# Seven gates of each layer's first mixer tile placed among the blocks ahead of it, in a two-layer decoder trunk on eight cores

### What does this kernel compute?

```python
for l in range(DEPTH):                                   # DEPTH = 2, D_MODEL = 1024
    h = rms_norm(x, norm1[l])
    x_pool, q, k, v, u_s, v_s, gates = jnp.split(h @ w_in[l], splits, axis=-1)
    y_a = pool_mixer(x_pool, w_pool[l], pool_scale[l]) @ w_proj_a[l]
    q = apply_rope(rms_norm(q, q_norm[l]), cos, sin)     # and k
    y_b = swa_attention(q, k, v, sinks[l]) @ w_proj_b[l] # window 128, blocks of 128
    y_c = spatial_gating(u_s, v_s, w_s[l], b_s[l], sgu_v_norm[l]) @ w_proj_c[l]
    g = jax.nn.sigmoid(gates).reshape(B, S, 3, D_MODEL)
    merged = g[:, :, 0] * y_a + g[:, :, 1] * y_b + g[:, :, 2] * y_c
    x = x + merged @ w_out[l]
    h = rms_norm(x, norm2[l])
    up = causal_dwconv(h @ w_up[l], conv_w[l], conv_b[l])
    gate, val = jnp.split(up, 2, axis=-1)
    x = x + (jax.nn.silu(gate) * val) @ w_down[l]
```

### Which lines change?

In layer 0, the first seven gates of tile 0 are issued among the blocks ahead of the tile; in layer 1, among the last blocks' outputs. ScalarE takes five of the seven tanh there, and two stay in the tile. Buffers `th` are numbered by `slot`, which shifts by one in layer 1, and ScalarE's wait for the last store (`d_fs[0]`) moves from the head of layer 1's tiles to ahead of the fifth tanh. At the junction, `u(1, 0)` goes behind a `down`, and on VectorE `rope_mul`, `rope_add` and a `mask` go ahead of a `down`.

```diff
+def slot(G):
+    return (G + G // (24 * NMT)) % 5
 # tensor_program, layer 0
     tm(0, 3, 0, 3)
+    gate(0, 0, 0, 0)
     pv(0, 1)
+    gate(0, 0, 0, 1)
     qk(0, 2, 0)
     qk(0, 2, 1)
+    gate(0, 0, 0, 2)
     fin(0, 1)
     tr(0, 3)
+    gate(0, 0, 1, 0)
     pv(0, 2)
     qk(0, 3, 0)
     qk(0, 3, 1)
+    gate(0, 0, 1, 1)
     fin(0, 2)
     norm(n_mix(0, 1), 0, 8, nextT())
+    gate(0, 0, 1, 2)
     pv(0, 3)
+    gate(0, 0, 2, 0)
     fin(0, 3)
     wp(0, 0)
 # the tiles' loop, the same for all seven (ScalarE: for five)
-            gate(l, tau, 0, 0)
+            if tau:
+                gate(l, tau, 0, 0)
...
 # tensor_program, the junction
                 qk(1, 2, 0)
+                down(l, f, 4, 11, NJ)
                 u(1, 0)
-                down(l, f, 4, 11, NJ)
...
                 fin(1, 1)
+                gate(1, 0, 0, 0)
                 pv(1, 3)
+                gate(1, 0, 0, 1)
                 fin(1, 2)
+                gate(1, 0, 0, 2)
                 fin(1, 3)
+                gate(1, 0, 1, 0)
+                gate(1, 0, 1, 1)
+                gate(1, 0, 1, 2)
                 wp(1, 0)
+                gate(1, 0, 2, 0)
 # scalar_program, layer 0
     tm_v(0, 3)
+    gate(0, 0, 0, 0)
     exp(0, 2, 0)
     exp(0, 2, 1)
+    gate(0, 0, 0, 1)
     fin(0, 1)
     tr(0, 3)
     squares(n_mix(0, 1), 0, 4)
+    gate(0, 0, 0, 2)
+    gate(0, 0, 1, 0)
     exp(0, 3, 0)
     exp(0, 3, 1)
     squares(n_mix(0, 1), 4, 8)
+    gate(0, 0, 1, 1)
     fin(0, 2)
     rsqrt(n_mix(0, 1))
 # scalar_program, the junction
-        if l == 1:
-            a.wait_ge(m.d_fs[0], 16 * ((8 * NFT - 1) // 3 + 1))
...
             fin(1, 1)
+            gate(1, 0, 0, 0)
             fin(1, 2)
+            gate(1, 0, 0, 1)
+            gate(1, 0, 0, 2)
             fin(1, 3)
+            gate(1, 0, 1, 0)
             wp(1, 0)
+            a.wait_ge(m.d_fs[0], 16 * ((8 * NFT - 1) // 3 + 1))
+            gate(1, 0, 1, 1)
 # vector_program, the junction
+            rope_mul(1, 2)
+            rope_add(1, 2)
             down(l, f, 2)
             mask(1, 1, 0)
-            rope_mul(1, 2)
-            rope_add(1, 2)
...
+            mask(1, 2, 0)
             down(l, f, 4)
             normed(1, 3)
             normed_v(1, 3)
-            mask(1, 2, 0)
             mask(1, 2, 1)
```

More of the change, by code:

```diff
@@ L586, in tensor_program @@
                 tm(l, nxt[0], 0, 3)
-            gate(l, tau, 0, 0)
-            gate(l, tau, 0, 1)
+            if tau:
+                gate(l, tau, 0, 0)
+            if tau:
+                gate(l, tau, 0, 1)
             branch(l, tau, 0, 0)
-            gate(l, tau, 0, 2)
-            gate(l, tau, 1, 0)
+            if tau:
+                gate(l, tau, 0, 2)
+            if tau:
+                gate(l, tau, 1, 0)
             branch(l, tau, 0, 1)
@@ L597, in tensor_program @@
                 tr(l, nxt[0])
-            gate(l, tau, 1, 1)
+            if tau:
+                gate(l, tau, 1, 1)
             if len(nxt) > 0:
                 qk(l, nxt[0], 0)
-            gate(l, tau, 1, 2)
+            if tau:
+                gate(l, tau, 1, 2)
             branch(l, tau, 1, 0)
@@ L610, in tensor_program @@
                 tm(l, nxt[1], 1, 3)
-            gate(l, tau, 2, 0)
+            if tau:
+                gate(l, tau, 2, 0)
             if len(nxt) > 0:
@@ L849, in gate @@
             a.wait_ge(m.v_g, 5 * ((G - 5) // 3) + (5, 3, 5)[(G - 5) % 3])
-        a.activation(out=m.th[G % 5][:, 0:w], in_=ps[:, G % 2, 0:w], func=AF.Tanh, scale=0.5).then_inc(m.a_g, 1)
+        a.activation(out=m.th[slot(G)][:, 0:w], in_=ps[:, G % 2, 0:w], func=AF.Tanh, scale=0.5).then_inc(m.a_g, 1)
     def tap(l, f, j):
@@ L1218, in gated @@
         G = 24 * T + 3 * c + n
-        th = m.th[G % 5][:, 0:w]
+        th = m.th[slot(G)][:, 0:w]
         v.wait_ge(m.a_g, G + 1)
@@ L1227, in add1 @@
         v.wait_ge(m.v_g, 40 * T + 5 * c + 2)
-        v.tensor_tensor(out=m.th[G % 5][:, 0:w], in0=m.th[G % 5][:, 0:w], in1=m.th[(G + 1) % 5][:, 0:w], op=ALU.add).then_inc(m.v_g, 1)
+        v.tensor_tensor(out=m.th[slot(G)][:, 0:w], in0=m.th[slot(G)][:, 0:w], in1=m.th[slot(G + 1)][:, 0:w], op=ALU.add).then_inc(m.v_g, 1)
     def add2(l, tau, c):
@@ L1235, in add2 @@
             v.wait_ge(m.t_wo, 8 * T)
-        v.tensor_tensor(out=m.merged[:, c, 0:w], in0=m.th[G % 5][:, 0:w], in1=m.th[(G + 2) % 5][:, 0:w], op=ALU.add).then_inc(m.v_g, 1)
+        v.tensor_tensor(out=m.merged[:, c, 0:w], in0=m.th[slot(G)][:, 0:w], in1=m.th[slot(G + 2)][:, 0:w], op=ALU.add).then_inc(m.v_g, 1)
     def wout(l, tau, c):
```

### What does the profiler show before the change?

The page is one execution under the profiler, slowest core; times in us unless marked ns, Lnnn a source line. Parts: engine busy times, 40 slices in busy tenths (PEclk is TensorE's granted clock), DMA queues, the critical chain, the costliest instruction groups (busy, mean ns, idle before and its releaser), DMA issues.

```text
span 1987.2 us, 38211 instructions; the slowest of 8 cores (1976.5 to 1987.2 us)
## 1 busy us (share of the span) xinstructions
PE 1883.6 (95%) x11795; PEld 1069.8 (54%) x11829; DVE 1357.4 (68%) x2620; ACT 987.6 (50%) x1827; POOL 210.3 (11%) x228
## 2 busy tenths in 40 slices
PE   4689999999999999999987899999999999999999
PEld 2365555555555555555543555555566555555555
DVE  4576666766496949494974667667656967777684
ACT  3555565554273626262644555555433645445362
POOL 4211011112010000000131111211120100000000
PEclk9699999999999999999998999999999999999999
DMA  9942203127994030302778031130289830212101
GB/s 176 171 77 67 77 21 96 41 57 138 187 182 124 1 112 1 97 16 73 131 131 153 24 86 52 46 96 22 75 151 181 170 92 25 81 40 66 48 22 57
DMA packets 110530, 172.14 MB, mean 87 GB/s; under 512 B 11264, under 2 KB 81152, under 8 KB 110336
## 3 DMA queue, kind: packets, MB, share of 16 engines
q0 software_dynamic: 31856, 63.41, 21.2%
q1 hardware_dynamic: 77616, 105.86, 18.6%
q10 hardware_dynamic: 864, 0.43, 0.1%
HBM read 198.43 MB, written 34.64 MB: 117 GB/s over the span
## 4 chain that ended last, share of the span: by engine, by line
PE 85%; DVE 5%; issue 4%; ACT 3%; DMA 2%; DVEq 0%; SPq 0%; ACTq 0%; POOL 0%; POOLq 0%
PE ps L536 31%; PE ps L548 15%; PE ps L493 14%; PE ps L398 8%; PE ps L523 6%; PE ps L511 5%; PE ps L471 1%; PE ps L374 1%; PE ps L420 1%; DMA Wq<-wq 1%; PE ps L433 1%; DVE th L1222 1%; ACT L786 1%; DMA x<-xf 1%; ACT ex L815 1%
## 5 line engine op out<-in xcount | busy, mean ns | idle before, releaser
L536 PE MATMUL ps<-hF,Wup 128*128 128x451 bf16 (+3 forms) x3520 | 650.3, 343 | 0.0
L1254 DVE SCALAR_TENSOR_TENSOR acc<-ps,vecs_s,acc 128x449 f32<-128x449 f32 (+3 forms) x880 | 531.1, 651 | 47.4 <-ACT acc L860 42.9
L860 ACT ACTIVATE acc<-ps,vecs_s 128x449 f32<-128x449 f32 (+3 forms) x440 | 308.5, 703 | 453.7 <-PE ps L536 448.5
L536 PEld LDWEIGHTS ps<-hF,Wup 128*128 128x128 bf16 x3520 | 343.0, 97 | 293.8
L493 PE MATMUL ps<-hM,Wgp 128*128 128x384 bf16 (+3 forms) x2304 | 380.3, 315 | 8.4 <-ACT th L850 8.4
L548 PE MATMUL ps<-gT,Wdn 128*128 128x449 bf16 (+3 forms) x1760 | 319.9, 342 | 0.0
L493 PEld LDWEIGHTS ps<-hM,Wgp 128*128 128x128 bf16 x2304 | 220.7, 98 | 133.7 <-issue 19.4
L548 PEld LDWEIGHTS ps<-gT,Wdn 128*128 128x128 bf16 x1760 | 170.8, 97 | 145.0 <-issue 0.9
L1222 DVE SCALAR_TENSOR_TENSOR th<-th,ps 128x384 f32<-128x384 f32 (+3 forms) x288 | 149.1, 518 | 121.6 <-PE ps L511 105.7
L850 ACT ACTIVATE th<-ps 128x384 f32<-128x384 f32 (+3 forms) x288 | 132.3, 465 | 164.3 <-PE ps L493 149.8
L1272 DVE TENSOR_TENSOR xf<-ps,xf 128x449 f32<-128x449 f32 (+3 forms) x80 | 47.0, 596 | 164.7 <-PE ps L548 125.5
(11 more groups left out here) (137 smaller groups left out, 1660.4 us busy)
## 6 DMA issues: line engine op xcount, KB each, us to landing
Wup<-wup POOLq DMA_DIRECT2D x44, 512.0 KB, 28.8
Wgp<-wgp POOLq DMA_DIRECT2D x16, 1024.0 KB, 24.4
x<-xr SPq DMA_DIRECT2D x72, 192.0 KB, 2.3
Wdn<-wdn POOLq DMA_DIRECT2D x16, 704.0 KB, 20.5
xr<-xw SPq DMA_DIRECT2D x40, 192.0 KB, 5.2
xna<-x SPq DMA_DIRECT2D x40, 192.0 KB, 4.3
xr<-x SPq DMA_DIRECT2D x40, 192.0 KB, 4.7
xn<-x SPq DMA_DIRECT2D x32, 225.5 KB, 6.3
```

The costliest lines, as they stand in the source:

```text
L536: i = t.matmul(ps[:, b, 0:w], lhsT=m.Wup[j][:, gv, kc, :], rhs=m.hF[:, kc, 0:w], start=(kc == 0), stop=(kc == 7))
L860: a.activation(out=m.acc[:, v % 3, gv, 0:w], in_=ps[:, (2 * v + gv) % 5, 2:2 + w], func=AF.Identity, scale=m.vecs[:, l, 62 + ch * 3 + 2:62 ...
L1254: v.scalar_tensor_tensor(out=acc, in0=ps[:, (2 * q + gv) % 5, k:k + w], scalar=m.vecs[:, l, 62 + ch * 3 + k:62 + ch * 3 + k + 1], in1=acc, ...
```

### How long did it take before?

| what | before |
|---|---|
| time, median of 3 runs | 1985.17 us (1984.32 to 1988.97) |
| the profiled execution: its own time | 1988.22 us |
| the profiled execution: span of the slowest core, 2 | 1987.2 us |
| spans of the eight cores | 1976.5 to 1987.2 us |
| TensorE (PE) busy | 1883.6 us, 95% |
| VectorE (DVE) busy | 1357.4 us, 68% |
| ScalarE (ACT) busy | 987.6 us, 50% |

### What did the forecast say?

Around the change it took the attention blocks' relay between engines and, in layer 1, the last store as the limit, not TensorE. Layer 0 gains about 1 us, layer 1 about 3: 1985.2 - 4 = about 1981 us, range 1974 to 1988.

### Did it help?

Change in run time: +0.36%.

| what | before | after |
|---|---|---|
| time, median of 7 runs each | 1987.74 us | 1995.59 us |
| ratio of the times, 95% interval | 1 | 1.0036 (1.0025 to 1.0048) |
| the profiled execution: its own time | 1988.22 us | 1992.38 us |
| spans of the eight cores | 1976.5 to 1987.2 us | 1984.6 to 1991.3 us |
| TensorE busy, slowest core | 1883.6 us | 1889.9 us |

The account below looks back on a forecast made before the run.

Parts of the forecast that it names:

- That TensorE is not the limit where the gates go: Ahead of layer 0's first tile and at the layers' junction, TensorE is busy only 6.13 and 5.26 of 10, 8.08 of 18 us.
- 3 us leave each tile: First tile of each layer: of seven gates' 6.8 us, four ahead of the next block's transposes give 1, three behind 2.
- a livelier clock: Layer 0: a livelier TensorE clock may return 1 us of the 3 us that table loads and tanh put back.
- the half clock behind the store: Junction: projections behind the store run at half clock, where eight took 3.57 us, costing 6 us more.
- Head of layer 0, a net +2 us: Ahead of layer 0's first tile: four table loads and five tanh add some 3 us; the clock may return 1.
- The seventh gate behind the store, +2.5 us: Junction: the seventh gate needs a bank freed behind the last store, so the next block's first projections start later: +2.5 us.
- The table load leaves the relay in layer 1 (-1.3): Layer 1: the table load no longer stands in the attention block's relay, saving 1.3 us.
- The value projection moved behind the down products (-1.3): Junction, counted for layer 1: the value projection moved behind the down products fills 1.3 us.
- The way to the other side: Strongest slower case: projections at half clock behind the store cost 6 us more, layer 0's tables 5: 1992 us; slower 0.11.

### Why was the prediction wrong?

The prediction gave 1981 us, 4 us faster, in a range of 1974 to 1988 us; measured were 1995.6 us, 7.2 us slower by the ratio (1.0036), which is just outside the "within 0.3%" that had a chance of 0.53; "slower" had 0.11. The main cause: the seven gates had filled waits of each layer's first tile, so moving them out gave the tile next to nothing and let TensorE idle until its clock fell (75.80 us against 74.25 before). At their new places they held up other work: the stretch ahead of layer 0's first tile grew by 3.15 us, and in layer 1 the seventh gate made the next block's projections wait for a store, about 4 us. With that one gate put back and the emptied waits filled with unread matmuls, the kernel took 0.9990 of the time before (0.9974 to 1.0006), some 9 us less than the changed kernel.

- **That TensorE is not the limit where the gates go: right, and not followed through.** The same holds in the tile that the gates left. There too TensorE waits for VectorE, to read the banks that the next tile's value projection `u` needs, and VectorE comes to that only behind a table load, the gelu and the sums. With the seven gates cut to one matmul each in their old places, the kernel took 1.0001 of the time before (0.9973 to 1.003), and layer 0's first tile 75.83 us, not less than 74.25.
- **3 us leave each tile: this step failed.** The first tile of layer 0 grew by 1.55 us (74.25 to 75.80). The forecast counted three gates behind the next block's transposes as 2 us of gain and four ahead of them as 1 us. Those four gave nothing: `u`, which stands between them and the transposes, started 12.0 us after the tile's start before and 12.4 us in the changed kernel. What the whole tile had to give shows when the waits are filled again with unread matmuls, so that the clock stays up: 73.65 us, 0.6 us less than before, not 3, and that within the spread of the cores (72.8 to 74.8 us before). Of the 2.2 us between this and 75.80, 1.5 us are `u` at the lower clock: behind a wait of 4.49 us its sixteen matmuls took 4.26 us instead of 2.76, and the transposes came behind `u`. Where the rest of the 2.2 us stands was not followed up. The forecast took the transposes to have started when their operand came; in the kernel before, it was done at 103.37 us and they started at 104.00, behind `u`, so a slower `u` moved them at once. The forecast looked for a livelier clock where gates were added and for the half clock behind the store, but not where gates were taken away. In layer 1, with the seventh gate put back, the stretch from the last down product through the first tile was 89.84 us, against 89.98 before, and 88.34 with the waits filled.
- **Head of layer 0, a net +2 us: about the right size, for the wrong reason.** The forecast put 3 us on ScalarE's table loads and tanh and took 1 us off for the clock. The head, from the first `u` to the first tile, grew by 3.15 us. With the moved gates cut to one matmul each, 2.74 of them went away: the matmuls themselves held up the relay of the attention blocks from engine to engine (0.89, 1.85, 1.40 and 1.85 us of the chain of waits), two of them at about twice the first one's time. ScalarE was to load four more tables; it loads one more, ahead of the logarithm. In the timeline the tanh follows the exponential with no load between:

```profile
68.61 1.09 ACT L841 ACTIVATE ex<-ps 128x512 bf16<-128x512 f32 x2 [0.39 <-PE ps L425]
69.59 0.38 ACT L876 ACTIVATE th<-ps 128x260 f32<-128x260 f32 x1
...
85.23 1.28 ACT L784 ACT_TABLE_LOAD   x1
86.53 0.58 ACT L784 ACTIVATE rs<-ps,cst 128x384 f32<-128x384 f32 x1
```

  The Trainium skill says so, in "ScalarE: Activation LUTs", section "Table sets: the hidden batching unit": an exponential and a tanh share one set, and the logarithm comes with an exponential in another. The trace agrees.
- **The seventh gate behind the store, +2.5 us: the mechanism was right, the size too small.** Putting that gate back gave 3.8 us by the times (1.0036 to 1.0017, the intervals overlapping a little), and the stretch from the last down product through layer 1's first tile fell from 95.16 to 89.84 us. The forecast priced two projections that no longer ran during the store; in front of them came the gate itself, which took 1.88 us behind 7.27 us of idle time, and behind them the slow `u`.
- **The table load leaves the relay in layer 1 (-1.3): seen.** In the trace the block's gelu there follows with no load before it; the load now stands ahead of the first moved tanh, at 1080.45 us. It was not tried alone.
- **The value projection moved behind the down products (-1.3): in line with the traces.** The stretch from layer 0's second tile to the last down product took 903.3 to 904.1 us in the five kernels with the new order and 904.7 to 905.1 us in the three with the old one. Some of VectorE's work was reordered with it, and neither was tried alone.
- **The way to the other side** named the half clock behind the store and ScalarE's tables, 1992 us. The half clock was there behind the store, on the seventh gate and on the first projections (eight matmuls took 1.91 us there and 1.04 us a block later), and it was there on `u`, where the forecast did not look; the tables were not.

What stays open: how the 7.2 us divide exactly. The stretches add up to 8.2 us, the change in layer 0 alone cost 3.6 us (1.0018), and the single terms overlap, since taking work out of one place also changes the clock of what follows.

### What carries over to other kernels?

Before moving work out of a busy-looking stretch, ask what ends each wait there: work that filled a wait on another engine's relay gave next to nothing here when it left. The same stretch with that work cut out, and once more with the idle time filled, would have shown it for the price of two runs. In an in-order queue, look at what stands behind a moved instruction: one gate that needs a bank freed behind a store held up two projections, sixteen matmuls, that before had run during that store. And an emptied wait on TensorE can cost more than it gives: the wait stays, as idle time, and the matmuls behind it can run at the lower clock (4.26 us here, where they had taken 2.76).

### What did the hardware show?

TensorE's granted clock fell while it waited: in the first tile of the changed kernel it was 1.00 up to 104 us, with the wait under way since about 100.6 us, and 0.50 from 105 to 108 us. Behind these 4.49 us with nothing to do, sixteen matmuls took 4.26 us at a mean grant of 0.64, part of them at 1.2 GHz and the rest at 2.4, and on some cores 5.28 us, near twice the 2.76 us that they take at 2.4 GHz. With 24 unread matmuls in the same wait, 1.83 us of it left idle, they took 2.76 us on all eight cores, and on core 5 the grant was 1.00 from 100 to 111 us, over the wait and `u`. The Trainium skill, "TensorE: Matmul & The Clock Gate", section "Part 1: The HAM clock gate (the "warmup" mystery)", puts it the same way round: the throttled state is the default, and activity releases it. With the one gate put back, adding this useless work took the kernel from 1.0017 (1.0006 to 1.0028) to 0.9990 (0.9974 to 1.0006) of the time before; the two intervals touch.
